# Indexer of a hybrid streaming step: key columns first, scores head by head between the later query products, memory keys and values last

## The chip, the cores and the metric

The kernel runs on one core of one Trainium2 chip. The metric is the device time of one execution in microseconds, the median of several runs. All arithmetic that counts is fp32; a product of two fp32 matrices is made as three passes on TensorE, with both operands split into a high and a low part.

## The reference, cut to what matters

One layer of an encoder over 1024 prompt rows and 64 sample rows, model width 1024. The part that the change touches is the indexer of the sparse attention and, beside it, the keys and values of the memory tokens:

```python
h = rms_norm(x, g_pre)                       # x: 1024 + 64 rows of 1024
p = h @ w_in                                 # among others: iq (8 heads x 64), ik (64), iw (8)
idx_logits = einsum('bthe,bse->bths', iq, ik) * IDX_DIM ** -0.5
score = einsum('bth,bths->bts', iw, relu(idx_logits))
score = where(admissible, score, -inf)       # keys up to the end of the query's chunk of 64
top_score, top_idx = lax.top_k(score, topk)  # 256 of up to 1024 keys; 80 of 320 for the sample rows
...
m = rms_norm(mem, g_mem)                     # 256 memory rows
mk, mv = m @ w_mk, m @ w_mv                  # 256 x 512 each, outputs of the step
```

Everything behind it (queries, keys, values, gating, the selection by score, attention, memory attention, the feed-forward part) stays as it is.

## The kernel before

The program is a chain of blocks. In each block every engine has its own instruction list, and semaphores order the lists against each other. A block ends for all five engines together: the first instruction of the next block waits on a barrier semaphore that names Pool, Activation, PE, DVE and SP.

The first block is `norm_inputs`. Eleven row tiles (8 of the prompt, 1 of the sample, 2 of the memory rows) are loaded, squared and summed on ScalarE, scaled on VectorE (L332), transposed on TensorE (L353), and split into a high part on ScalarE (L319) and a low part on VectorE (L341). Between the transposes TensorE already makes the first product of the next block, in nine parts.

The second block is `index_scores`. Weights come through `WeightStream`: SyncE loads 128x1024 tiles into a ring of two raw buffers (`load`, L141), ScalarE copies the high part (`split_hi`, L149) and GpSimd subtracts for the low part (`split_lo`, L155) into a ring of four slots. A load waits until the tile two before it is split, and `split_hi` waits until TensorE has used up the slot. The tiles are, before: four of query columns (two heads each), one of 72 key columns (64 of the key, 8 head weights), four of the memory keys' weights and four of the memory values'.

Query tile j goes, as a product of 72 matmuls, to three PSUM banks; ScalarE copies the high part (L432) and VectorE subtracts for the low part (L486), after which the banks are free. The key columns are copied to `i_ikr`, widened by the transposed cache keys, split into `i_ikh` and `i_ikl`, and transposed back for the output and the head weights `i_iws`.

The scores are made in 56 units: one unit is one row tile i of the seven in `SEL` (prompt tiles 2 to 7 with 384 to 1024 keys, and the sample rows with 320) and one head h. TensorE multiplies (L561, two matmuls for each half), ScalarE applies the relu in place in PSUM (L469), and VectorE multiplies with the head weight and adds to the running score in `mask` (L503 for the first head, L506 for the others). Before, the order is row tile by row tile with all eight heads in a row, so each VectorE addition waits for the one just before it, and three pairs of PSUM banks take turns.

The memory products are 4 x 24 matmuls of 512 columns (`mkv_matmul`, L533). Their results are copied to `i_mkv` (L460) and stored by SyncE. Behind these stores, on the same SyncE list, stand the loads of the four query weight tiles that the third block begins with, and GpSimd makes both parts of these four (`split_both`, L162 and L155) before it may leave the second block:

```python
for u in range(4):
    ...
    sync.wait_ge(mkv_done, u + 1)
    sync.dma_start(...)
for n, tile in enumerate(by_features(c.w_in[0], C_Q)):
    c.w.load(sync, NW + n, tile)
```

The third block, `project_select`, starts with TensorE's query and key products and VectorE's search for the 256th score.

## Time and profile before

| | |
|---|---|
| median of 3 runs | 1733.08 us (1729.17 to 1738.94) |
| profiled execution | 1734.82 us, of which the span of the profile is 1732.7 us |
| mean granted TensorE clock | 0.977 |
| busy share of the span | PE 93%, PEld 80%, DVE 52%, ACT 36%, POOL 28% |
| first block | 0 to 49.2 us |
| second block | 49.2 to 177.5 us |
| third block and all that follows | from 177.5 us |

Times below are microseconds from the start of the span. PE is TensorE's matmul, PEld its weight load, DVE is VectorE, ACT is ScalarE, POOL is GpSimd, SP is SyncE; L12 is line 12 of the kernel. A line of the timeline holds start, duration, engine, line, operation, output<-input, shapes, count, and in brackets the idle time of the engine before it with what ended it.

### The profile page before, as it was taken

How to read it: one execution, taken by the hardware profiler on the slowest of the kernel's cores; microseconds unless marked ns; L12 is line 12 of the kernel's file. 1: busy time of each engine (PE TensorE's matmuls, PEld its weight loads, DVE VectorE, ACT ScalarE, POOL GpSimd, SP SyncE). 2: the span in 40 equal slices, each digit the busy share in tenths (PEclk: the TensorE clock that was granted, in tenths of full speed). 3: DMA queues.
4: the chain of work that ended last, by engine and by line, in shares of the span. 5: the costliest groups of instructions: out<-in, count | busy, mean ns of one | idle time of the engine just before them, and what ended most of it. 6: DMA issues, size and time to landing. Idle time of an engine off the chain costs nothing. (4 is left out here: it accounts for less than half of the span.)

```text
span 1732.7 us, 23114 instructions
## 1 busy us (share of the span) xinstructions
PE 1606.3 (93%) x8523; PEld 1388.4 (80%) x8523; DVE 899.8 (52%) x1381; ACT 627.4 (36%) x1303; POOL 486.9 (28%) x335
## 2 busy tenths in 40 slices
PE   5989999999788879998999999999999999999995
PEld 5966999878566558787878888898888888988884
DVE  6238899896455555414573433334344333343438
ACT  5247576952566653223543111111111111111112
POOL 5133121136665423112024212221121222121216
PEclk9999999999899999998999999999999999999999
DMA  6122211111100033233042111111111111111106
GB/s 200 58 68 61 86 50 37 55 62 46 51 29 29 13 122 122 79 101 100 10 156 80 47 49 48 48 36 48 36 39 34 48 48 48 36 44 41 36 13 182
DMA packets 88198, 108.28 MB, mean 62 GB/s; under 512 B 6080, under 2 KB 65216, under 8 KB 88128
## 3 DMA queue, kind: packets, MB, share of 16 engines
q1 hardware_dynamic: 88128, 107.35, 20.0%
q8 instruction: 44, 0.72, 0.2%
q14 instruction: 26, 0.21, 0.0%
HBM read 88.05 MB, written 19.28 MB: 62 GB/s over the span
## 5 line engine op out<-in xcount | busy, mean ns | idle before, releaser
L155 POOL TENSOR_TENSOR w_lo_ring<-w_raw_ring,w_hi_ring 128x1024 fp32r<-128x1024 f32 (+1 forms) x97 | 237.4, 2458 | 812.3 <-ACT w_hi_ring L149 811.8
L2069 DVE TENSOR_TENSOR f_y<-f_y,ps 128x512 f32<-128x512 f32 (+1 forms) x288 | 195.6, 685 | 257.7 <-PE ps L200 257.7
L186 PE MATMUL ps<-hth,w_hi_ring 128*128 128x384 f32 (+2 forms) x1176 | 267.1, 330 | 4.3 <-PEq L1753 1.8
L186 PE MATMUL ps<-hth,w_lo_ring 128*128 128x384 f32 (+2 forms) x1176 | 265.9, 329 | 0.0
L186 PE MATMUL ps<-htl,w_hi_ring 128*128 128x384 f32 (+2 forms) x1176 | 265.8, 329 | 0.0
L200 PE MATMUL ps<-w_hi_ring,f_fh 128*128 128x512 f32 (+1 forms) x576 | 226.8, 394 | 18.8 <-DVE f_y L2069 18.8
L200 PE MATMUL ps<-w_hi_ring,f_fl 128*128 128x512 f32 (+1 forms) x576 | 224.7, 390 | 0.0
L200 PE MATMUL ps<-w_lo_ring,f_fh 128*128 128x512 f32 (+1 forms) x576 | 224.5, 390 | 0.0
L186 PEld LDWEIGHTS ps<-hth,w_hi_ring 128*128 128x128 f32 (+1 forms) x1176 | 202.7, 188 | 8.4 <-issue 5.3
L186 PEld LDWEIGHTS ps<-hth,w_lo_ring 128*128 128x128 f32 (+1 forms) x1176 | 202.3, 188 | 0.6
L186 PEld LDWEIGHTS ps<-htl,w_hi_ring 128*128 128x128 f32 (+1 forms) x1176 | 202.2, 188 | 0.6
L149 ACT ACTIVATE w_hi_ring<-w_raw_ring 128x1024 fp32r<-128x1024 f32 (+1 forms) x91 | 94.5, 1054 | 283.2 <-PE ps L200 265.1
L2055 DVE TENSOR_TENSOR f_sq<-f_relu 128x1088 f32<-128x1088 f32 x32 | 55.6, 1738 | 196.9 <-ACT f_relu L2026 196.9
L200 PEld LDWEIGHTS ps<-w_hi_ring,f_fh 128*128 128x128 f32 (+1 forms) x576 | 104.6, 182 | 51.7 <-DVE f_y L2069 27.4
L2026 ACT ACTIVATE f_relu<-ps 128x768 f32<-128x768 f32 x64 | 36.5, 622 | 281.6 <-PE ps L186 281.6
L200 PEld LDWEIGHTS ps<-w_lo_ring,f_fh 128*128 128x128 f32 (+1 forms) x576 | 104.7, 182 | 26.5
L200 PEld LDWEIGHTS ps<-w_hi_ring,f_fl 128*128 128x128 f32 (+1 forms) x576 | 104.8, 182 | 24.9
L1025 DVE TENSOR_SCALAR_CACHE_REDUCE p_junk<-mask,p_cand 128x512 uint8<-128x512 f32 (+3 forms) x132 | 117.1, 943 | 12.3 <-DVE p_bits L1049 12.0
L1354 DVE CUSTOM_DVE_ANT_0 h_s<-ps,mask 128x128 f32<-128x128 f32 (+8 forms) x72 | 52.2, 727 | 71.4 <-PE ps L1377 70.3
L824 ACT ACTIVATE p_act_junk<-mask,p_neg_t 128x384 int8<-128x384 int16 (+5 forms) x96 | 73.2, 771 | 7.2 <-DVE mask L1062 7.2
L1407 PE MATMUL ps<-ident,h_s 128*128 128x128 f32 (+2 forms) x312 | 51.3, 287 | 22.3 <-ACT h_rsum L1258 17.5
L2059 DVE TENSOR_TENSOR f_fl<-f_sq,f_fh 128x1088 fp32r<-128x1088 f32 x32 | 55.8, 1744 | 20.7 <-ACT f_fh L2033 20.7
(243 smaller groups left out, 2577.6 us busy)
## 6 DMA issues: line engine op xcount, KB each, us to landing
w_raw_ring<-in_w SPq DMA_DIRECT2D x64, 512.0 KB, 3.9
w_raw_ring<-in_w_in SPq DMA_DIRECT2D x24, 512.0 KB, 3.8
n_xin<-in_x_prompt SPq DMA_DIRECT2D x8, 512.0 KB, 6.0
w_raw_ring<-in_w_o SPq DMA_DIRECT2D x8, 512.0 KB, 3.7
oe_x<-in_x_prompt SPq DMA_DIRECT2D x8, 512.0 KB, 4.6
x<-oe_new SPq DMA_DIRECT2D x8, 512.0 KB, 5.3
me_x<-x SPq DMA_DIRECT2D x8, 512.0 KB, 4.1
x<-me_new SPq DMA_DIRECT2D x8, 512.0 KB, 5.0
```

What stands on the lines that cost most here:

```text
L149: act.activation(self.hi[:, slot, 0:width], self.raw[:, g % 2, 0:width], ACT.Copy).then_inc(self.hi_done, 1)
L155: pool.tensor_tensor(self.lo[:, slot, 0:width], self.raw[:, g % 2, 0:width], self.hi[:, slot, 0:width].bitcast(F32), ALU.subtract).then_in ...
L186: last = pe.matmul(c.ps[0:width, bank + b, 0:size], part[:, slot, k * width:(k + 1) * width], x[:, k, o:o + size], start=(k == 0 and n == ...
L200: last = pe.matmul(out, x[k], w[k], start=(k == 0 and n == 0), stop=(k == len(xh) - 1 and n == 2))
L824: act.activation(act_junk[0:r, j % 2, 0:n], act_scores(j, low), ACT.Sign, bias=neg_t[0:r, now, j:j + 1], accum_out=sums[0:r, j:j + 1]).the ...
L1025: dve.tensor_scalar(junk[0:P, j % 2, 0:LIM[t]], score(t), cand[:, j:j + 1].bitcast(F32), None, op, ALU.add, accum_out=count[:, j:j + 1]).t ...
L1354: dve.tensor_tensor_reduce(out=s.rearrange("p (b n) -> p b n", b=n), in0=ps[0:r, 2 * (g % 2):2 * (g % 2) + n, 0:LIM[i] // n], in1=c.mask[0 ...
L1407: last = pe.transpose(ps[0:k, 4 + q % 2, x * r:(x + 1) * r], sm[0:r, g % 3, j * P:j * P + k], c.ident[0:r, 0:r])
L2026: act.activation(dst, src, ACT.Relu).then_inc(relu_done, 1)
L2055: dve.tensor_tensor(sq[:, :], relu[:, :], relu[:, :], ALU.mult).then_inc(sq_done, 1)
L2059: dve.tensor_tensor(fl[:, s % 2, j, :], sq[:, :], fh[:, s % 2, j, :].bitcast(F32), ALU.subtract).then_inc(f_lo, 1)
L2069: dve.tensor_tensor(out, out, ps[0:r, u % 2, :], ALU.add).then_inc(y_added, 1)
```

## The change

The weights' order becomes: key columns, four query tiles, memory keys, memory values. The product made between the transposes of the first block is now that of the key columns (72 wide) instead of query tile 0. The second block then does the cache transposes, query tile 0, the transposes of the keys, query tile 1, and begins scores while query tile 2 is made: scores are ordered head by head (all seven row tiles of head 0, then of head 1, ...), two units behind each eighth of query tile 2's and 3's product. Scores take turns in two pairs of banks instead of three. The 96 memory products come last, six behind each unit from unit 34 on, with a PSUM bank and an SBUF buffer for each of the four results.

```diff
-    return 4 if j % 2 == 0 else 1
+IK_BANK = 4
+INDEX_WIDTHS = [KD * IKW] + [W] * 12
+def index_tiles(c):
+    return [c.w_in[0].rearrange("(k p) n -> p k n", p=P)[:, :, C_IK:C_IK + IKW]] + by_features(c.w_in[0], C_IQ) + by_rows(c.w_mk[0]) + by_rows(c.w_mv[0])
...
-                        last = gemm_features(c, pe, 0, IQ_BANK(0), blocks=(b, ), ks=(range(0, 3), range(3, 6), range(6, KD))[n % 3])
+                        last = gemm_features(c, pe, 0, IK_BANK, IKW, blocks=(b, ), ks=(range(0, 3), range(3, 6), range(6, KD))[n % 3])
...
-    mkv = m.put("i_mkv", [P, 2, 512])
+    mkv = m.put("i_mkv", [P, 4, 512])
...
-    units = [(i, h) for i in SEL for h in range(HEADS)]
-    MKV = 3 * KD
-    mkv_at = (4, 4 + MKV // 2)
+    units = [(i, h) for h in range(HEADS) for i in SEL]
+    US = len(SEL)
+    BEHIND_2, BEHIND_3 = 2 * US, 2 * US + 4
+    LATE = BEHIND_3 + 2 * KD
+    MKV = 8 * 12
+    SPREAD = 16
+    def iq_bank(j):
+        return 4 if j == 1 else 0
+    def score_bank(u):
+        return 3 + 2 * (u % 2)
+    MKV_BANK = [0, 1, 2, 7]
+    def mkv_before(u):
+        return MKV if u >= LATE + SPREAD else max(0, u - LATE) * MKV // SPREAD
...
             for u, (i, h) in enumerate(units):
+                if u == BEHIND_2:
+                    iq_part(2)
+                    split(7)
+                if u == LATE:
+                    iq_part(3)
+                    split(8)
                 r, n = rows_of(i), len(halves(LIM[i]))
                 act.wait_ge(qk_done, u + 1)
-                b = 1 + 2 * (u % 3)
+                b = score_bank(u)
                 s_ = ps[0:r, b:b + n, 0:LIM[i] // n]
                 act.activation(s_, s_, ACT.Relu).then_inc(relu_done, 1)
-                if u in (0, 2, 4, 6):
-                    split(9 + u // 2)
-                for v in range(2):
-                    if u == mkv_at[v] + MKV // 2 + 1:
-                        mkv_leave(2 + v)
+                for x in range(mkv_before(u) // 12, mkv_before(u + 1) // 12):
+                    if x < 4:
+                        split(9 + x)
+                    if x % 4 == 3:
+                        mkv_leave(x // 4 * 2)
+                        mkv_leave(x // 4 * 2 + 1)
...
-                    dve.wait_ge(score_done, u)
+                    dve.wait_ge(score_done, u - US + 1)
...
+            pe.wait_ge(cache_in, 16)
+            for b in range(2):
+                last = pe.transpose(ps[0:HD, 7, b * P:(b + 1) * P], cik[:, b, :], c.ident[:])
+            last.then_inc(ctr_done, 1)
+            iq_tile(0, range(KD))
...
+            iq_tile(1, range(KD))
+            u = 0
+            for k in range(KD):
+                iq_tile(2, range(k, k + 1))
+                if k:
+                    for _ in range(2):
+                        scores(u)
+                        u += 1
+            while u < BEHIND_3:
+                scores(u)
+                u += 1
+            for k in range(KD):
+                iq_tile(3, range(k, k + 1))
+                for _ in range(2):
+                    scores(u)
+                    u += 1
+            while u < len(units):
+                scores(u)
+                u += 1
+                if u == LATE + 1:
+                    pe.wait_ge(iq_lo, 16)
+                for g in range(mkv_before(u - 1), mkv_before(u)):
+                    mkv_matmul(g)
```

In `scores(u)` TensorE waits from the third unit on until `score_done` says that the unit two before it has been added.

The instruction lists show three places. First TensorE's list where the second block begins in the changed kernel (L579 is the transpose of the cache keys, L186 a product of query tile 0):

```order
L277 UNCONDITIONAL_BRANCH
L533 UNCONDITIONAL_BRANCH [waits barrier_Pool_Activation_PE_DVE_SP_release]
L579 MATMUL ps<-ident,i_cik 64x128 [waits i_cache_in]
L579 MATMUL ps<-ident,i_cik 64x128
L186 MATMUL ps<-hth,w_hi_ring 128x384 [waits w_lo_done,w_hi_done]
```

Before, the two cache transposes stood behind query tile 3; now they are the block's first work, and wait for a load that is issued when the block begins.

Second TensorE's list of the changed kernel around unit 34, the first unit behind query tile 3 (L550 are score matmuls, L572 memory products):

```order
L550 MATMUL ps<-i_ikh,i_iq 64x320 [waits i_score_done]
L550 MATMUL ps<-i_ikl,i_iq 64x320
L572 MATMUL ps<-w_hi_ring,mth 128x512 [waits w_lo_done,w_hi_done,i_iq_lo]
L572 MATMUL ps<-w_hi_ring,mtl 128x512
L572 MATMUL ps<-w_lo_ring,mth 128x512
L572 MATMUL ps<-w_hi_ring,mth 128x512
L572 MATMUL ps<-w_hi_ring,mtl 128x512
L572 MATMUL ps<-w_lo_ring,mth 128x512
L550 MATMUL ps<-i_ikh,i_iq 128x384 [waits i_score_done]
L550 MATMUL ps<-i_ikl,i_iq 128x384
```

The first memory product waits for the low parts of query tile 3, whose banks it takes; six memory products stand between two units.

Third ScalarE's list, where the last two memory results leave PSUM. Before (L460 copies a result to `i_mkv`, L469 is a unit's relu):

```order
L469 ACTIVATE ps<-ps 128x2x384 [waits i_qk_done] x6
L460 ACTIVATE i_mkv<-ps 128x512 [waits i_mkv_out1,w_used]
L469 ACTIVATE ps<-ps 128x2x384 [waits i_qk_done] x2
L469 ACTIVATE ps<-ps 128x2x448 [waits i_qk_done] x8
L469 ACTIVATE ps<-ps 128x1024 [waits i_qk_done] x8
L469 ACTIVATE ps<-ps 64x320 [waits i_qk_done] x8
L393 UNCONDITIONAL_BRANCH
```

And of the change (L471 copies the results, L484 is a unit's relu):

```order
L484 ACTIVATE ps<-ps 128x384 [waits i_qk_done]
L471 ACTIVATE i_mkv<-ps 128x512 [waits w_used] x2
L484 ACTIVATE ps<-ps 128x512 [waits i_qk_done]
L484 ACTIVATE ps<-ps 128x2x320 [waits i_qk_done]
L484 ACTIVATE ps<-ps 128x2x384 [waits i_qk_done]
L484 ACTIVATE ps<-ps 128x2x448 [waits i_qk_done]
L484 ACTIVATE ps<-ps 128x1024 [waits i_qk_done]
L484 ACTIVATE ps<-ps 64x320 [waits i_qk_done]
L411 UNCONDITIONAL_BRANCH
```

Before, 26 units stood behind the last copy; now 6 do. What waits for this copy is the same in both: SyncE's last store, and behind it the four query weight loads. GpSimd's list behind them (before; the changed one reads the same):

```order
L162 CAST w_hi_ring<-w_raw_ring 128x1024 [waits w_loaded1,w_used]
L155 TENSOR_TENSOR w_lo_ring<-w_raw_ring,w_hi_ring 128x1024 [waits w_hi_done]
L162 CAST w_hi_ring<-w_raw_ring 128x1024 [waits w_loaded0]
L155 TENSOR_TENSOR w_lo_ring<-w_raw_ring,w_hi_ring 128x1024 [waits w_hi_done]
L162 CAST w_hi_ring<-w_raw_ring 128x1024 [waits w_loaded1]
L155 TENSOR_TENSOR w_lo_ring<-w_raw_ring,w_hi_ring 128x1024 [waits w_hi_done]
L162 CAST w_hi_ring<-w_raw_ring 128x1024 [waits w_loaded0]
L155 TENSOR_TENSOR w_lo_ring<-w_raw_ring,w_hi_ring 128x1024 [waits w_hi_done]
```

No row of it moves; what moves is the moment at which its first load may be issued.

## Rows read from the trace of the kernel before

**Rows 1.** Busy time by stretch: PE, PEld, DVE, ACT, POOL, granted clock, DMA share, GB/s.
```profile
111.00:128.00 17.00, 11.64 (x38) 8.75 (x39) 7.29 (x13) 9.65 (x17) 9.46 (x4) 0.80 0.35 109
...
160.00:172.00 12.00, 9.43 (x33) 5.09 (x32) 11.16 (x10) 8.78 (x10) 6.82 (x4) 1.00 0.17 45
...
178.00:292.00 114.00, 114.00 (x689) 113.99 (x688) 103.56 (x252) 75.40 (x226) 23.38 (x10) 1.00 0.21 61
```

**Rows 2.** Timeline of DVE, PE and SP where the second block ends.
```profile
172.78 4.42 DVE L506 SCALAR_TENSOR_TENSOR mask<-ps,i_iws,mask 64x320 f32<-64x320 f32 x7
177.56 0.48 DVE L988 MEMSET mask<- 64x64 f32 x6 [0.36 <-PEq L393]
...
177.67 0.73 PE L186 MATMUL ps<-hth,w_hi_ring 128*128 128x384 f32 x3 [1.57 <-PEq L393]
```

**Rows 3.** Timeline of ACT, SP and POOL: last memory result to last query weight.
```profile
147.67 0.60 ACT L460 ACTIVATE i_mkv<-ps 128x512 f32<-128x512 f32 x1
...
148.72 11.59 SPq L141 DMA_DIRECT2D w_raw_ring<-in_w_in  x4
...
164.92 2.39 POOL L155 TENSOR_TENSOR w_lo_ring<-w_raw_ring,w_hi_ring 128x1024 fp32r<-128x1024 f32 x1
```

**Rows 4.** Timeline of POOL and DVE in the first block, and the key tile's low part.
```profile
14.41 2.35 POOL L155 TENSOR_TENSOR w_lo_ring<-w_raw_ring,w_hi_ring 128x1024 fp32r<-128x1024 f32 x1 [0.37 <-ACT w_hi_ring L149]
54.48 1.44 POOL L155 TENSOR_TENSOR w_lo_ring<-w_raw_ring,w_hi_ring 128x576 fp32r<-128x576 f32 x1 [10.10 <-ACT w_hi_ring L149]
...
14.56 3.28 DVE L332 SCALAR_TENSOR_TENSOR n_xn<-n_xin,n_rs,n_g 128x1024 f32<-128x1024 f32 x1
18.89 1.27 DVE L332 SCALAR_TENSOR_TENSOR n_xn<-n_xin,n_rs,n_g 128x1024 f32<-128x1024 f32 x1
```

**Rows 5.** Where the second block begins: SP, PE; and the cache load's time to landing.
```profile
49.21 0.38 SPq L396 DMA_DIRECT2D i_cik<-in_cache_idx_k  x1
49.41 0.73 PE L186 MATMUL ps<-hth,w_hi_ring 128*128 128x384 f32 x3 [0.59 <-PEq L273]
...
DMA to landing us min/median/max: 1.8/1.8/1.8
```

**Rows 6.** Timeline of ACT and DVE where query tiles leave PSUM.
```profile
61.67 2.28 ACT L432 ACTIVATE i_iq<-ps 64x768 fp32r<-64x768 f32 x4 [7.27 <-PE ps L186]
63.98 1.06 ACT L149 ACTIVATE w_hi_ring<-w_raw_ring 128x1024 fp32r<-128x1024 f32 x1
73.67 2.28 ACT L432 ACTIVATE i_iq<-ps 64x768 fp32r<-64x768 f32 x4 [8.63 <-PE ps L186]
...
62.51 2.75 DVE L486 TENSOR_TENSOR i_iq<-ps,i_iq 64x768 fp32r<-64x768 f32 x4 [9.70 <-ACT i_iq L432]
```

**Rows 7.** Timeline of PE and ACT in one unit of 1024 keys.
```profile
165.34 0.50 PE L561 MATMUL ps<-i_ikh,i_iq 128*128 128x512 f32 x1 [0.19 <-DVE mask L506]
...
166.57 1.01 ACT L469 ACTIVATE ps<-ps 128x1024 f32<-128x1024 f32 x1 [0.38 <-PE ps L561]
```

**Rows 8.** Groups by shape: VectorE's addition of a unit of 1024 keys.
```profile
L506 DVE SCALAR_TENSOR_TENSOR mask<-ps,i_iws,mask 128x1024 f32<-128x1024 f32 x7 | 9.0, 1283 | 0.7
```

**Rows 9.** Timeline of PE: two units of 384 keys, and two memory products in a row.
```profile
111.03 0.44 PE L561 MATMUL ps<-i_ikh,i_iq 128*128 128x384 f32 x1 [0.90 <-ACT i_ikn L451]
...
113.10 0.44 PE L561 MATMUL ps<-i_ikh,i_iq 128*128 128x384 f32 x1 [0.76 <-DVE mask L503]
...
97.53 0.39 PE L533 MATMUL ps<-w_hi_ring,mth 128*128 128x512 f32 x1
97.76 0.39 PE L533 MATMUL ps<-w_hi_ring,mtl 128*128 128x512 f32 x1
```

**Rows 10.** Timeline of PE behind its longest wait in the block.
```profile
122.04 0.79 PE L561 MATMUL ps<-i_ikh,i_iq 128*128 128x512 f32 x1 [3.07 <-DVE mask L506]
122.63 0.63 PE L561 MATMUL ps<-i_ikl,i_iq 128*128 128x512 f32 x1
...
128.66 0.39 PE L561 MATMUL ps<-i_ikh,i_iq 128*128 128x512 f32 x1
```

145 lines of the change are left out of this document (69 added, 76 removed).

## Prediction

> **What bounds the kernel now.** I read the busy time by stretch first, then the timelines of all engines at the ends of the second block, then the stretch between. Behind the second block TensorE is busy for all of the 114 us from 178 on [rows 1]. So what comes later is set by when that block ends, and a change in the second block moves the end of the kernel one for one. The block ends at 177.2 with VectorE's last addition; PE, idle for 1.57 us, and DVE go on together at 177.56 to 177.67 [rows 2], as the barrier in the instruction lists demands. From 160 to 172 DVE is busy for 11.16 of 12 us [rows 1]: the end of the block is DVE's additions, at 1.28 us for a unit of 1024 keys [rows 8], and TensorE waits there. GpSimd is not late: its last low part, of query weight 3, ends at 164.92 + 2.39 = 167.3, that is 9.9 us before the block's end [rows 3]. But look at what it waits for. The last memory result leaves PSUM at 147.67 + 0.60 = 148.27, SyncE issues the first query weight load at 148.72, and GpSimd is through with the four tiles 19.0 us after 148.27 [rows 3]. This chain of load, copy and subtraction, four times through two raw buffers, is a fixed 19.0 us from the last memory result on, and the block can't end before it. Before, 9.9 us of cover lie over it.
>
> **The change, part by part.** All times are on the clock of the trace before.
>
> *First block.* The product made there has as many matmuls and streamed columns as before, so I give it the same time. The tile is 72 wide: GpSimd's low part takes 1.44 instead of 2.35 us [rows 4]. Before, the scaling of row tile 2 on VectorE takes 3.28 us beside it, against 1.27 us for the next one alone [rows 4]: it ends at 17.84, 1.08 us behind GpSimd's 16.76. If VectorE waits for GpSimd's end, the shorter operation gives back about 1.1 us (0.9 of length, and an earlier start because ScalarE's copy is shorter too), and the chain of scaling, transpose and copy carries it to the block's end. If the 3.28 us were a fixed price of running beside GpSimd, it would give nothing. I take 1.1, bounds 0 and 1.2. The Trainium skill, page "SBUF — State Buffer", section "Who interferes with whom", says that such a pair fully blocks and the loser waits out the other's whole instruction; by it the sum keeps the 1.1 us, by the other reading it would be 1.1 us higher. The trace fits the rule.
>
> *Begin of the second block.* TensorE's first work is now the transpose of the cache keys. Their load is issued at 49.21 and lands 1.8 us later [rows 5], so TensorE starts at about 51.1 instead of 49.41: 1.7 us of new wait. Query tile 0 follows, 12.0 us (ScalarE's copies behind two tiles stand at 61.67 and 73.67 [rows 6]), to 63.4. Key transposes 0.8, query tile 1 to 76.2. The copies and low parts of tile 0 are covered by this. Two eighths of tile 2 (1.5 us each) bring TensorE to 79.2, and scores begin.
>
> *What a unit costs.* On TensorE, 0.23 us for a matmul of 512 columns [rows 9]; by columns a unit of 384 to 1024 keys takes 0.35, 0.46, 0.59, 0.69, 0.80 and 0.92 us, the sample unit 0.30: 4.1 us a head. With two pairs of banks TensorE may begin unit u only when unit u-2 is added. That loop is read directly for 384 keys: 113.10 - 111.03 = 2.07 us [rows 9]. For 1024 keys: 1.23 us from TensorE's start to ScalarE's, 1.01 for the relu [rows 7], 1.28 for the addition [rows 8], 0.1 for two hand-overs: 3.6 us. The others lie between. VectorE no longer waits for its own last addition, but it isn't the limit here.
>
> *Units 0 to 13 inside tile 2* (79.2 on). Work is 6 x 1.5 + 8.2 = 17.2 us. A pair (one eighth plus two units, 2.3 to 3.2 us) mostly covers the loop; where 896 and 1024 are followed by the short 320 and 384 it doesn't, 1.0 us each time; with unit 1's wait for tile 1's low parts 1.7 us in all. TensorE is at 98.1.
>
> *Units 14 to 17.* ScalarE copies tile 2 (2.28 us), splits a weight (1.06 us) and only then does the relu of unit 14; VectorE's low parts take 2.75 us beside it [rows 6]. Nothing stands in TensorE's list to fill this but units that need these relus. Followed hand over hand: unit 14 starts at 100.35 (unit 12, of 1024 keys, added), 16 at 104.05, 17 at 104.75. Work 2.1 us, waits 5.2: 105.45.
>
> *Units 18 to 33 inside tile 3.* 12.0 + 9.9 us of work, 2.1 of waits as above: 129.5.
>
> *Tile 3 leaves PSUM.* Unit 34 waits for unit 32 (131.05). The memory products need tile 3's banks, so they wait for all its low parts: relu 33 to 130.85, copies to 133.1, low parts, which VectorE begins behind addition 33, to 135.0. That is 5.5 us with 0.3 of work in it.
>
> *Units 35 to 49 with the 96 memory products.* 96 x 0.23 = 22.1 and 8.5 for the units: 30.6 us, to 165.6. Here TensorE is the limit (two periods of 1.96 us exceed the loop), and weights arrive in time, though the last by little. The last two results are copied by 165.6 + 0.3 + 1.1 = 167.0.
>
> *Clock.* TensorE's granted clock is 0.80 in 111 to 128 [rows 1]: behind a wait of 3.07 us at 122.04 a matmul of 512 columns takes 0.63 us, and 0.39 again at 128.66 [rows 10]; for 6 us the engine ran at 1.2 instead of 2.4 GHz. Before, this cost little, since additions were the limit. The change makes two such waits, at 98 to 104 and at 129.5 to 135, and TensorE is the limit behind both. Six slow microseconds lose 3 us of work; behind the second I count 3, behind the first 2 (part of it falls into waits): 5 us. Bounds: nothing, and 9 if the 2.3 us at the block's begin and the pair waits slow it as well. What speaks against the change on a page: the Trainium skill, "TensorE: Matmul & The Clock Gate", section "Loop structure matters more than you think", wants matmuls back to back and the PSUM copies beside them, not waits between; by the rule the 5 us stand, without it the sum would be 5 us lower.
>
> *The end.* The last memory result leaves at 167.0 - 1.1 + 5 = 170.9 instead of 148.27. VectorE has six units left, about 8.4 us by half their loops, and is done at about 180. GpSimd's 19.0 us start at 170.9: 189.9. The barrier waits for the later: 189.9 - 177.2 = 12.7 us more. Moving the last copy from 26 units ahead of the end to 6 ahead takes the cover from the query weights, and the block ends in 10 us in which only SyncE's loads and GpSimd work. The four stores still land long before. Sum on the profiled execution: 1734.8 + 12.7 = 1747.5 us; it lies 1.7 us above the median of the runs, so I forecast 1746. The unknown terms span 189.9 - 5 - 0.1 to 189.9 + 4 + 1.1, and the hand-followed waits may be off by 3 either way.
>
> **Rivals.**
> *The tail stays hidden, no change.* The same 14.5 us of waits that I followed from unit to unit might be half as long. If the last memory result left by 158 instead of 170.9, GpSimd would be through by 177 and the block would end as before, with the additions. For it: TensorE's bare work from 51.1 to that point is only 101 us, so with no waits and no slow clock the result would leave at 152.4 and GpSimd be through at 171.4, and this kernel would even gain. Against it: both tile hand-overs are two copies in series on one engine, whose durations the trace has. Time 1730 to 1740. 0.18.
> *Faster.* Scores start 32 us earlier (79.2 instead of 111.03 [rows 9]), and addition no longer waits on addition. If the waits were nearly nothing, additions would be done by 165 and the block end at 171 with GpSimd's tail: 1734 - 6 and the 1.1 of the first block, 1726. It decides where the waits fall under 3 us together. 0.05.
> *Clock at the low level throughout.* If the pairs' small waits keep TensorE at 1.2 GHz over tiles 2 and 3, matmul work of 46 us there takes up to twice as long, less the waits that it fills. For half of it slow: some 12 us more, 1758. Against it: from 160 to 172 PE is busy 9.43 of 12 us at full clock [rows 1], less densely than it would be here. 0.09.
> *The forecast*, GpSimd's query weights end the block 5 to 19 us later than it ends now: 0.68, with its own range 1738 to 1753.
>
> **How the numbers follow.** Half a per cent, 8.7 us, is about what a measurement of this kernel tells from no change. The forecast's range lies mostly above it: 0.61 of 0.68 is slower; with the clock rival slower is 0.70. Same has 0.07 of the forecast and most of the first rival: 0.24. Faster 0.06. The range 1737 to 1754 leaves out the faster rival, most of the clock rival and part of the first.
>
> **What would show it.** In the changed kernel's timeline: PE's first work of the second block at about 50, its wait ended by the cache load; scores from about 78; PE idle twice for 3 to 5 us between query tiles, and the granted clock under 1 behind them; the last copy to `i_mkv` near 171; DVE's last addition near 180; POOL's last low part of a query weight near 190 and PE's first matmul of the third block right behind it, its wait ended by the barrier. From there on all as before, shifted. I am wrong if DVE's last addition is within 1 us of the block's end, if PE's waits in the block sum to under 8 us, or if a later block has another length.

## The result, and the profile after

The changed kernel takes 1750.14 us (median of 4 runs, 1748.57 to 1754.62); beside it the kernel before took 1731.74 us (4 runs, 1729.17 to 1738.94). The ratio is 1.0097 with a 95% interval of 1.0070 to 1.0125: slower. A later comparison of the same two kernels, 6 runs against 17, gives 1.0085 (1.0065 to 1.0104). The forecast was 1746, range 1737 to 1754, slower at 0.70.

The profiled execution of the changed kernel has a span of 1746.4 us, 13.7 more than before. The third block now begins at 189.78 instead of 177.56 us: 12.2 of the 13.7. The other 1.5 us lie in the blocks behind.

The first view is the end of the block in the timeline of the changed kernel (it answers to [rows 2, 3]); behind the count stands the idle time of the engine and what ended it.

```profile
168.58 1.09 ACT L471 ACTIVATE i_mkv<-ps 128x512 f32<-128x512 f32 x2 [0.92 <-PE ps L572]
169.21 1.52 SPq L423 DMA_DIRECT2D o_mvp<-i_mkv  x2
170.83 11.77 SPq L141 DMA_DIRECT2D w_raw_ring<-in_w_in  x4
175.30 1.04 POOL L162 CAST w_hi_ring<-w_raw_ring 128x1024 fp32r<-128x1024 f32 x1 [18.64 <-DMA w_raw_ring<-in_w_in]
176.19 1.73 DVE L530 SCALAR_TENSOR_TENSOR mask<-ps,i_iws,mask 128x1024 f32<-128x1024 f32 x2 [1.20 <-ACT ps L484]
187.05 2.34 POOL L155 TENSOR_TENSOR w_lo_ring<-w_raw_ring,w_hi_ring 128x1024 fp32r<-128x1024 f32 x1
189.78 0.48 DVE L1032 MEMSET mask<- 64x64 f32 x6 [11.86 <-PEq L411]
189.89 1.24 PE L186 MATMUL ps<-hth,w_hi_ring 128*128 128x384 f32 x3 [14.34 <-PEq L411]
```

The last memory result is copied by 169.67. SyncE issues the two stores, then the four query weight loads; GpSimd begins at 175.30 and is through at 189.39, which is 19.7 us behind the copy. VectorE had been done since 177.92 and stands idle for 11.86 us, TensorE for 14.34. Their wait is put down to the barrier, and the only engine with work up to the barrier is GpSimd.

The second view is the same kernel's PE timeline at the two places where a query tile leaves PSUM.

```profile
98.43 0.41 PE L550 MATMUL ps<-i_ikh,i_iq 128*128 128x384 f32 x1 [2.22 <-DVE mask L530]
...
102.22 0.64 PE L550 MATMUL ps<-i_ikh,i_iq 128*128 128x320 f32 x1 [2.69 <-DVE mask L530]
...
130.93 0.36 PE L550 MATMUL ps<-i_ikh,i_iq 128*64 128x320 f32 x1 [1.25 <-DVE mask L530]
...
134.90 0.80 PE L572 MATMUL ps<-w_hi_ring,mth 128*128 128x512 f32 x1 [3.47 <-DVE i_iq L502]
135.50 0.63 PE L572 MATMUL ps<-w_hi_ring,mtl 128*128 128x512 f32 x1
135.93 0.63 PE L572 MATMUL ps<-w_lo_ring,mth 128*128 128x512 f32 x1
...
140.80 0.39 PE L550 MATMUL ps<-i_ikh,i_iq 128*128 128x512 f32 x1
141.03 0.40 PE L550 MATMUL ps<-i_ikl,i_iq 128*128 128x512 f32 x1
```

The waits come in two pairs, of 4.9 and 4.7 us together. Behind the second, matmuls of 512 columns start 0.43 us apart (135.50 to 135.93) until about 140.6, and 0.23 apart from 140.80 on. The third view gives the busy time by stretch of the same kernel: PE, PEld, DVE, ACT, POOL, granted clock, DMA share, GB/s.

```profile
98.00:106.00 8.00, 4.87 (x17) 4.38 (x18) 5.81 (x10) 4.95 (x8) 2.36 (x1) 0.61 0.17 65
106.00:131.00 25.00, 22.38 (x122) 20.31 (x121) 14.10 (x17) 11.80 (x17) 0.00 (x0) 0.99 0.00 1
131.00:137.00 6.00, 2.53 (x7) 1.83 (x8) 4.33 (x6) 3.35 (x6) 2.36 (x1) 0.74 0.00 0
137.00:170.00 33.00, 32.59 (x144) 27.19 (x143) 12.83 (x15) 16.33 (x24) 9.62 (x4) 0.94 0.25 73
...
180.00:191.00 11.00, 1.11 (x4) 1.14 (x5) 1.08 (x11) 0.00 (x0) 8.87 (x5) 0.50 0.35 97
```

TensorE is at 1.2 GHz for part of the stretch behind each pair of waits and back at 2.4 GHz between them (0.99). In 137 to 170 it is busy 32.59 of 33 us: here it is the limit. From 180 to 191 GpSimd is busy and hardly anything else is.

### The profile page after: what moved, and what is told of

The parts are those of the page before. It is cut to its first block and busy times, and to the rows that moved or that the text cites. A ratio compares the mean times of both kernels' runs of the same rounds, so it can differ in the third digit from the quotient of the medians.

```text
span 1746.4 us, 23114 instructions
## 1 busy us (share of the span) xinstructions
PE 1602.6 (92%) x8523; PEld 1392.3 (80%) x8523; DVE 900.2 (52%) x1381; ACT 627.6 (36%) x1303; POOL 487.5 (28%) x335
## 5 line engine op out<-in xcount | busy, mean ns | idle before, releaser
L186 PE MATMUL ps<-hth,w_hi_ring 128*128 128x384 f32 (+3 forms) x1176 | 268.4, 332 | 16.5 <-PEq L411 14.3
L186 PE MATMUL ps<-htl,w_hi_ring 128*128 128x384 f32 (+3 forms) x1176 | 267.2, 331 | 0.0
L186 PE MATMUL ps<-hth,w_lo_ring 128*128 128x384 f32 (+3 forms) x1176 | 266.7, 330 | 0.0
L200 PE MATMUL ps<-w_hi_ring,f_fh 128*128 128x512 f32 (+1 forms) x576 | 226.8, 394 | 18.7 <-DVE f_y L2113 18.7
L186 PEld LDWEIGHTS ps<-hth,w_hi_ring 128*128 128x128 f32 (+1 forms) x1176 | 203.6, 189 | 20.5 <-issue 17.1
L186 PEld LDWEIGHTS ps<-hth,w_lo_ring 128*128 128x128 f32 (+1 forms) x1176 | 202.7, 189 | 0.8
L186 PEld LDWEIGHTS ps<-htl,w_hi_ring 128*128 128x128 f32 (+1 forms) x1176 | 202.7, 189 | 0.5
L2099 DVE TENSOR_TENSOR f_sq<-f_relu 128x1088 f32<-128x1088 f32 x32 | 55.6, 1737 | 196.9 <-ACT f_relu L2070 196.9
```

What stands on the lines that cost most here:

```text
L186: last = pe.matmul(c.ps[0:width, bank + b, 0:size], part[:, slot, k * width:(k + 1) * width], x[:, k, o:o + size], start=(k == 0 and n == ...
L200: last = pe.matmul(out, x[k], w[k], start=(k == 0 and n == 0), stop=(k == len(xh) - 1 and n == 2))
L2099: dve.tensor_tensor(sq[:, :], relu[:, :], relu[:, :], ALU.mult).then_inc(sq_done, 1)
```

## The experiments

In the texts on record the theories are worded anew for each run. In short: the **tail theory** is that of the prediction, that the block ends with GpSimd's query weights, a fixed time behind the last memory result. Its rivals are that VectorE's additions or the scores end the block, that a delay of the second block is not passed on one for one, and that something of the change acts on the blocks behind it, or that the chip itself makes these longer or shorter from execution to execution. "Block end" is the start of VectorE's first instruction of the third block.

**The tail, taken out of the end.** The four query weights are loaded ahead of the last two stores, and in the order in which slots of the ring come free (1, 2, 3, 0); nothing else is touched.

```diff
             for u in range(4):
+                if u == 2:
+                    for n, q in enumerate((1, 2, 3, 0)):
+                        c.w.load(sync, NW + n, by_features(c.w_in[0], C_Q)[q])
                 ...
-            for n, tile in enumerate(by_features(c.w_in[0], C_Q)):
-                c.w.load(sync, NW + n, tile)
...
-            c.w.wait_used(pool, NW)
-            for n in range(AHEAD):
-                c.w.split_both(pool, NW + n, n)
+            for n, q in enumerate((1, 2, 3, 0)):
+                c.w.wait_used(pool, NW - 3 + n)
+                c.w.split_both(pool, NW + n, q)
```

> The four query weight tiles of the third block are loaded and split in the order 1, 2, 3, 0, each as soon as the memory products have used up its slot, instead of all four behind the last memory result. Theory A (the second block ends late only because GpSimd's chain of query weights starts at the last memory result and takes 19.7 us): the last memory result still leaves PSUM near 169.7, GpSimd is through by about 173 to 175, the block ends with VectorE's last addition at 178, 11.4 us earlier than in the changed kernel; TensorE no longer stands idle for 14 us and starts the third block at full clock, 1.4 us more. Time 12 to 13 us below the changed kernel, within 0.3 per cent of the kernel before. Theory B (TensorE's own waits inside the block set the time, the tail only fills what would be lost anyhow): at most 2 us below the changed kernel.

Measured: 1742.07 us (6 runs, 1739.5 to 1744.68) beside 1733.54 of before, ratio 1.0055 (1.0037 to 1.0074). The timeline of this kernel at the block's end:

```profile
155.62 11.73 SPq L141 DMA_DIRECT2D w_raw_ring<-in_w_in  x4
168.58 1.09 ACT L472 ACTIVATE i_mkv<-ps 128x512 f32<-128x512 f32 x2 [0.92 <-PE ps L573]
171.91 2.37 POOL L155 TENSOR_TENSOR w_lo_ring<-w_raw_ring,w_hi_ring 128x1024 fp32r<-128x1024 f32 x1
178.25 0.48 DVE L1033 MEMSET mask<- 64x64 f32 x6 [0.36 <-PEq L411]
```

The last memory result leaves PSUM at the same moment as in the changed kernel, 168.58, but the block ends at 178.25: 11.5 us earlier, with VectorE, which waits 0.36 us. GpSimd's last low part ends at 174.28 (171.91 + 2.37). So the tail theory holds for the block. The total is 8 us under the changed kernel's, where 12 to 13 were expected, and still 8.5 us over before, although the block end is only 0.7 to 3.4 us later than in two traces of before (177.56 and, below, 174.86). That difference is the subject of the last experiments.

**The loads alone.** Only the first two query weights are loaded ahead of the last two stores; GpSimd still waits for all slots.

```diff
             for u in range(4):
+                if u == 2:
+                    for n in range(2):
+                        c.w.load(sync, NW + n, by_features(c.w_in[0], C_Q)[n])
                 ...
-            for n, tile in enumerate(by_features(c.w_in[0], C_Q)):
-                c.w.load(sync, NW + n, tile)
+            for n in range(2, 4):
+                c.w.load(sync, NW + n, by_features(c.w_in[0], C_Q)[n])
```

> Only the first two query weight loads are moved ahead of the last two stores on SyncE's list; GpSimd still waits for the last memory product before it touches any of the four. Theory A: the first copy of a query weight begins near 168.7 instead of 175.3, the third and fourth load are issued when the first and second tile are split, and GpSimd is through near 182.8 instead of 189.4: 6 to 7 us less, and VectorE's last addition stays at 178. Theory B: at most 2 us less.

Measured in one run: 1745.68 us, block end 184.64. GpSimd's first copy starts at 170.11, released by TensorE's last memory product in place of a load, and its last low part ends at 184.3. GpSimd's four copies and subtractions and the loads between them take 14.1 us here (170.11 to 184.25), as in the changed kernel (175.30 to 189.39). From the end of the last memory copy (171.17) to their end it is 13.1 us instead of 19.7. Of the 6.6 us between, 5.6 are the first load's way behind the copy and the two stores (169.67 to 175.30 in the changed kernel), and 1.1 come from GpSimd's start ahead of the copy's end. The last result is 1.5 us later than in the changed kernel, though nothing ahead of it was edited. The busy time by stretch where the second block begins shows why, in the changed kernel (first row) and in this one:

```profile
47.00:55.00 8.00, 5.66 (x35) 5.56 (x35) 0.24 (x1) 3.55 (x6) 1.25 (x1) 1.00 0.50 140
...
47.00:55.00 8.00, 5.68 (x27) 5.64 (x27) 0.18 (x1) 3.94 (x7) 1.68 (x1) 0.79 0.49 140
```

TensorE is busy for the same time, but at a granted clock of 0.79 instead of 1.00 it gets through fewer matmuls. The clock of this stretch is also 0.79 with the early tail, in the second trace of the changed kernel and with the pair of the first block, and 1.00 in the two experiments that follow.

**The cache keys loaded in the first block.** `i_cik` is loaded by SyncE behind the row tiles of the first block.

```diff
 # norm_inputs, and the same line in index_scores for i_cik and i_cache_in
+    cik, cache_in = c.cik_early
...
 # norm_inputs, sync, behind the loads of the row tiles
+            sync.dma_start(cik[:], c.cache_idx_k[0, 0].rearrange("(b p) e -> p b e", p=P)).then_inc(cache_in, 16)
 # index_scores, sync
-            sync.dma_start(cik[:], c.cache_idx_k[0, 0].rearrange("(b p) e -> p b e", p=P)).then_inc(cache_in, 16)
```

> Only the cache keys' load is moved, from the first place of the second block to the end of the first block's loads, so that TensorE needn't wait 2.3 us for it. If the block is one chain from TensorE's first product to GpSimd's last low part, everything behind moves by 1.8 us: last memory result at 167.9, block end at 187.6. Rival: the later hand-overs between engines absorb it, and the block ends within 0.5 us of 189.4.

Measured in one run: 1745.19 us, block end 186.37, last memory result 165.45 + 1.09, which is 3.1 us earlier. TensorE's 2.3 us for the load have become 0.4 us of its sequencer. Of the 3.1 us, the smaller wait explains 1.9, and 0.6 more lie ahead of the block (its first issue by SyncE is at 46.92 instead of 47.51). From TensorE's first work in the block to the last memory result it is 118.6 us here and 119.1 in the changed kernel, both at a clock of 1.00 in 47 to 55; in the four traces at 0.79 it is 119.9, 120.0, 120.7 and 120.7. So the wait is carried to the last result in full, and of more there is no proof. The block end moved by 3.4 us, as the chain behind the copy took 19.4 instead of 19.7.

**The tile hand-overs filled.** 18 of the 96 memory products (six each of three weights) are put into the waits behind query tiles 2 and 3, the other 78 are spread behind 13 units, and the first result's bank becomes 7, so that it needs no bank of a query tile. `SPLIT_AT` and `DONE_AT` tell ScalarE where the weights are now split and the results copied.

```diff
-    MKV = 8 * 12
-    SPREAD = 16
+    EARLY = [(x, i) for x in range(3) for i in range(6)]
+    REST = [(x, i) for x in range(8) for i in range(12) if x > 2 or i >= 6]
+    DONE_AT = [6, 12, 18, 30, 42, 54, 66, 78]
+    MKV = len(REST)
+    SPREAD = 13
+    SPLIT_AT = {LATE + 1: 9, LATE + 3: 10, LATE + 5: 11, LATE + 7: 12}
-    MKV_BANK = [0, 1, 2, 7]
+    MKV_BANK = [7, 0, 1, 2]
...
             while u < BEHIND_3:
+                if u in (BEHIND_2, BEHIND_2 + 2):
+                    for x, i in EARLY[3 * (u - BEHIND_2):3 * (u - BEHIND_2) + 6]:
+                        mkv_matmul(x, i)
...
                 if u == LATE + 1:
+                    for x, i in EARLY[12:]:
+                        mkv_matmul(x, i)
                     pe.wait_ge(iq_lo, 16)
...
```

> 18 of the 96 memory products (one result's first three quarters, in bank 7) are put where TensorE waits while a query tile leaves PSUM: six ahead of unit 14, six ahead of unit 16, six behind unit 34; the other 78 follow in 13 portions of six. The tail behind the last memory result is left as it is. If TensorE's waits and the low clock behind them are what makes the last result late: the granted clock stays near 1 in 98 to 106 and in 135 to 141, and the last result leaves 4.1 us earlier for the moved work and up to 4.5 us more for the clock, at 161 to 165.5; the block ends 19.7 us behind that, at 181 to 185. Rival: the clock falls anyway, since waits of 1 to 2 us remain; then 4 us less and no more. By theory B additions set the end, and since they wait for the same hand-overs the block's end moves by under 2 us.

Measured in one run: 1744.25 us, block end 180.21. The timeline of ACT, and the busy time of the two stretches behind the hand-overs in this kernel:

```profile
159.88 1.09 ACT L475 ACTIVATE i_mkv<-ps 128x512 f32<-128x512 f32 x2 [0.48 <-PE ps L575]
```

```profile
98.00:106.00 8.00, 6.16 (x31) 5.32 (x32) 6.71 (x10) 5.03 (x9) 2.37 (x1) 1.00 0.19 62
...
134.00:144.00 10.00, 10.00 (x42) 8.45 (x41) 2.91 (x4) 4.57 (x7) 4.82 (x3) 0.84 0.33 107
```

The PE timeline of this kernel at the four waits, and behind the last of them:

```profile
98.51 0.41 PE L554 MATMUL ps<-i_ikh,i_iq 128*128 128x384 f32 x1 [0.82 <-DVE mask L534]
...
102.30 0.42 PE L554 MATMUL ps<-i_ikh,i_iq 128*128 128x320 f32 x1 [1.33 <-DVE mask L534]
...
129.06 0.36 PE L554 MATMUL ps<-i_ikh,i_iq 128*64 128x320 f32 x1 [1.25 <-DVE mask L534]
...
133.03 0.51 PE L575 MATMUL ps<-w_hi_ring,mth 128*128 128x512 f32 x1 [2.08 <-DVE i_iq L506]
...
133.86 0.63 PE L575 MATMUL ps<-w_hi_ring,mth 128*128 128x512 f32 x1
134.29 0.63 PE L575 MATMUL ps<-w_hi_ring,mtl 128*128 128x512 f32 x1
...
137.35 0.39 PE L575 MATMUL ps<-w_hi_ring,mtl 128*128 128x512 f32 x1
137.58 0.39 PE L575 MATMUL ps<-w_lo_ring,mth 128*128 128x512 f32 x1
```

The last result is 8.7 us earlier, and three things share this. The 18 products that now lie in waits are 18 x 0.23 = 4.1 us; the four waits sum to 5.5 us instead of 9.6. With 13 portions in place of 16, three score units that stood ahead of the last product now stand behind it (nine instead of six), which is 1.6 us by the prediction's prices for 1024, 320 and 384 keys. That leaves 3.0 us for the clock, and the rows agree. Behind tile 2 TensorE no longer falls to 1.2 GHz (1.00 in place of 0.61), which gives back 2.0 us. Behind tile 3 matmuls start 0.43 us apart from 133.86 to about 137.1 only, where in the changed kernel it was from 134.90 to about 140.6: 1.1 us less of low clock, and some 1.5 us that remain. So the price of the clock in the changed kernel was about 4.6 us. The block end moved by 9.6 us, 0.9 more than the last result, since the chain behind the copy took 18.9 us here.

**All three.** Query weights early, cache keys early and waits filled, in one kernel.

> Early query weights, early cache load and filled waits together. The last memory result leaves at 161.0 - 3.1 = 157.9 and GpSimd isn't the end any more; VectorE's last addition ends at 174.5 - 3.1 = 171.4, so the third block begins near 171.8, 5.8 us before the kernel before. Theory C: behind the block 1555 to 1562 us, time 1729 to 1736, ratio 0.997 to 1.002. Theory D with the lengths that the variants had (1559 to 1562): 1733 to 1736, ratio 0.999 to 1.002.

Measured: 1733.87 us (12 runs, 1727.94 to 1739.06) beside 1734.38, ratio 0.9994 (0.9981 to 1.0007). The block ends at 172.56 with VectorE (GpSimd is through at 166.59), 2.3 to 5.0 us earlier than in the two traces of before, but the median is the same.

**The products spread further.** The same kernel with the 78 products behind 18 units instead of 13.

```diff
-    SPREAD = 13
+    SPREAD = 18
```

> All three edits together as before (query weights early, cache load early, waits filled), and the remaining 78 memory products spread behind 18 of the late units in place of 13. With 13, the last nine units stand bare: they are limited by the loop through two pairs of banks at about 1.4 us each, while their TensorE work is some 0.6 us. Theory (the bare units at the end are what is left of the loop's price): with products between 18 units fewer units are bare, the block ends at 167 us (165.5 to 168.5) in place of 172.6, and the last memory result leaves PSUM at about 163, so that GpSimd and the stores are through before it. With what follows the second block at 1556 to 1562 us as in the runs so far the median is 1726 to 1731, ratio to before 0.995 to 0.998. Rival: VectorE's additions, not the bare loops, set the end, since 56 units take the same sum on VectorE; then the end stays at 171 to 173 and the ratio at 0.999 to 1.000.

Measured: 1731.54 us (12 runs, 1724.61 to 1736.71) beside 1734.92, ratio 0.9978 (0.9961 to 0.9994). The timeline of this kernel at the block's end:

```profile
161.52 1.09 ACT L477 ACTIVATE i_mkv<-ps 128x512 f32<-128x512 f32 x2 [0.47 <-PE ps L577]
...
166.69 1.73 DVE L536 SCALAR_TENSOR_TENSOR mask<-ps,i_iws,mask 128x1024 f32<-128x1024 f32 x2 [1.27 <-ACT ps L490]
168.79 0.48 DVE L1042 MEMSET mask<- 64x64 f32 x6 [0.36 <-PEq L417]
```

The block ends 3.8 us earlier than with 13 units. That is less than the 5.6 us that were expected, and just outside the bound of 4.1; what follows the block took 1565.2 us in this trace, outside the 1556 to 1562. The rival left the end at 171 to 173, so most of it was set by the bare units, and not by the additions. This is the best version of the study: it beats the changed kernel by 1.1%, and the kernel before by 0.2%, which the interval only just tells from nothing, though its block ends 6 to 9 us earlier than before.

**The pair in the first block.** In the changed kernel GpSimd's low part of the key tile is made over 1024 columns again; the 448 more are zeros that nobody reads.

```diff
+    fill_done = sem("n_fill_done")
...
+            pool.memset(c.w.raw[:, 0, KD * IKW:W], 0.0).then_inc(fill_done, 1)
+            pool.memset(c.w.hi[:, 0, KD * IKW:W].bitcast(F32), 0.0).then_inc(fill_done, 1)
+            pool.wait_ge(fill_done, 2)
...
-                    c.w.split_lo(pool, lo_at.index(t), lo_at.index(t), width=INDEX_WIDTHS[lo_at.index(t)])
+                    c.w.split_lo(pool, lo_at.index(t), lo_at.index(t))
```

> The changed kernel with one edit in its first block: GpSimd's low part of the key tile is made over 1024 columns again in place of 576 (the 448 more are zeros and nobody reads them); the weight itself stays 72 wide. Theory (VectorE's scaling of row tile 2 waits for the end of the GpSimd instruction beside it): that scaling goes from 1.97 back to about 2.9 us, and the second block's first SyncE issue from 47.5 to 48.4 (48.2 to 48.8), so that most of what the first block gained comes from this pair. Rival (the gain of 1.7 us came from ScalarE's shorter copy of the weight, or from loads that land earlier): the issue stays at 47.3 to 47.8 though the GpSimd instruction takes 2.35 us again. Block end some 0.9 us later than 189.5 by the first, as in the changed kernel by the second.

Measured in one run: 1750.72 us, block end 191.32. The timeline of POOL, DVE and SP, first of the changed kernel, then of this one:

```profile
14.08 1.42 POOL L155 TENSOR_TENSOR w_lo_ring<-w_raw_ring,w_hi_ring 128x576 fp32r<-128x576 f32 x1 [0.45 <-ACT w_hi_ring L149]
14.60 1.97 DVE L336 SCALAR_TENSOR_TENSOR n_xn<-n_xin,n_rs,n_g 128x1024 f32<-128x1024 f32 x1
...
47.51 0.38 SPq L414 DMA_DIRECT2D i_cik<-in_cache_idx_k  x1
```

```profile
13.64 2.35 POOL L155 TENSOR_TENSOR w_lo_ring<-w_raw_ring,w_hi_ring 128x1024 fp32r<-128x1024 f32 x1
14.15 2.92 DVE L340 SCALAR_TENSOR_TENSOR n_xn<-n_xin,n_rs,n_g 128x1024 f32<-128x1024 f32 x1
...
47.92 0.38 SPq L418 DMA_DIRECT2D i_cik<-in_cache_idx_k  x1
```

The scaling is 2.92 us long again. It ends 1.08 us behind GpSimd's instruction here (17.07 and 15.99), 1.07 in the changed kernel (16.57 and 15.50), and 1.08 before (the prediction's own difference from [rows 4]): VectorE's end follows GpSimd's end, wherever VectorE began. The issue at 47.92 is under the 48.2 that was expected, but the first row tile arrives at a different moment in each trace. From VectorE's first scaling to that issue it is 38.5 and 38.2 us in two traces of the changed kernel (9.00 to 47.51, 8.18 to 46.41), 39.5 here (8.41 to 47.92), and 40.5 and 40.3 before (8.73 to 49.21, 8.57 to 48.85). So the pair is worth 1.0 to 1.3 us of a gain of about 2.0 us. What gives the rest was not tried; ScalarE's copy of the key tile's high part, which takes 0.67 us in place of 1.05, stayed short in this run.

**A pure delay.** The kernel before, with VectorE writing a spare tile behind its last addition: once for 0.59 us, or eleven times.

```diff
+    pad = m.put("i_pad", [P, 1024])
+    pad_done = sem("i_pad_done")
...
+            for x in range(11):      # 1 in the short form, 640 columns wide
+                if x:
+                    dve.wait_ge(pad_done, x)
+                dve.memset(pad[:, 0:1024], 0.0).then_inc(pad_done, 1)
```

> The kernel before with 11 VectorE instructions of about 1.1 us on an unused tile behind the last score: the second block ends some 12 us later, with TensorE idle, as in the changed kernel, and nothing else is touched. Theory A: this reproduces the changed kernel: block end at 189 to 190, the third block 1.4 to 1.7 us longer since TensorE starts it at the low clock, and a time 13 to 18 us above the kernel before, ratio 1.0075 to 1.0105. Theory B: the delay of a wait at the block's end isn't what the change costs, and it differs from the changed kernel by more than 4 us.

> The kernel before with one VectorE instruction of about 0.6 us on an unused tile behind the last score, so that the third block begins where it does with the early query weights, at 178.2. Theory C: the attention block may take 187 to 190 us here as well, and the time lies up to 6 us above the kernel before although only 0.6 us of work is added. Theory D: 0.6 us more in all, and the surplus of the early query weights over the kernel before is a matter of their own second block.

> The kernel before, unchanged, for a second trace. Behind the second block it took 1555.1 us, of which the attention block 183.1; the changed kernel took 1556.6 and 187.9 there, and the three variants with a shorter second block 1558.9 to 1561.8 and 187.4 to 190.4, with the same instruction lists. Theory C (how TensorE's clock falls in the attention block depends on when that block begins, and differs from one execution to the next): this second trace shows an attention block unlike 183.1, anywhere from 183 to 190. Theory D (the length is fixed by the program): 183.1 again to within 0.5.

Measured: the long form 1747.19 us (4 runs, 1745.82 to 1753.08), ratio 1.0073 (1.0057 to 1.0090), block end 187.43; the short one 1735.69 (10 runs), ratio 1.0010 (0.9997 to 1.0023), block end 175.51; before itself, profiled once more, 1733.9 us with a span of 1731.8 and a block end of 174.86. The long form's PE timeline where the third block begins:

```profile
187.54 1.25 PE L186 MATMUL ps<-hth,w_hi_ring 128*128 128x384 f32 x3 [14.55 <-PEq L395]
188.59 1.11 PE L186 MATMUL ps<-htl,w_hi_ring 128*128 128x384 f32 x3
189.50 1.11 PE L186 MATMUL ps<-hth,w_lo_ring 128*128 128x384 f32 x3
```

Which block end of before is the usual one? From TensorE's first product in the block to VectorE's last addition it is 127.8 us in the trace that the prediction was read from, and 125.4, 125.5 and 125.5 us in the second trace and the two padded ones, whose lists are the same up to there. The wait of 3.07 us of [rows 10] is 1.01, 0.99 and 0.74 us in those three; here it is in the second trace's PE timeline:

```profile
121.20 0.50 PE L561 MATMUL ps<-i_ikh,i_iq 128*128 128x512 f32 x1 [1.01 <-DVE mask L506]
```

So 174.86 is the better measure of before. A delay of 12.6 us against it (187.43 - 174.86), with nothing else changed, costs 0.73%, or 12.6 us (9.9 to 15.6 by the interval). The changed kernel's block ends 14.2 and 14.9 us behind it and costs 0.85 and 0.97%, or 14.7 and 16.8 us. Against the padded kernel its block ends 1.6 to 2.4 us later, and its median is 2.9 us higher (1750.08 and 1750.14 against 1747.19). So the delay of the block's end is nearly all of the result; up to 2 us are left for anything else. The short form adds 0.65 us to the block's end and 1.3 us to the median, and by its interval the latter can't be told from nothing.

**The changed kernel again.**

> The changed kernel once more, nothing edited, for a second trace and a tighter ratio. The block end is set by a chain and repeats: 188.5 to 190.5 us. What follows the second block repeats only within some us if the granted clock there differs from execution to execution: attention block 183 to 190 us in place of 187.9, all that follows 1553 to 1562 us. If instead something of the change acted on the later blocks, attention would stand at 187.9 again within 0.5 us and all that follows at 1556.6 within 1. Ratio 1.007 to 1.0125 by either.

Measured: 1750.08 us (6 runs, 1746.03 to 1752.85), ratio 1.0085, span 1748.7, block end 189.01. The block end repeats to 0.8 us. The attention block stands at 187.7, but all that follows the second block took 1559.6 us, 3 more than in the first trace, so it does differ between executions of one kernel, as the next table shows.

The table holds the time from block to block, from the first load that SyncE issues in each, in us; "feed-forward" ends with SyncE's last store, 3.3 us ahead of the span's end, which the last column includes. All instruction lists from the third block on are the same in all these kernels.

| kernel | third block begins | third | attention | mix | memory | feed-forward | all from the third on |
|---|---|---|---|---|---|---|---|
| before | 177.6 | 276.7 | 183.1 | 173.5 | 114.7 | 803.8 | 1555.1 |
| before, again | 174.9 | 278.5 | 187.9 | 171.7 | 111.5 | 804.0 | 1556.9 |
| changed | 189.8 | 278.4 | 187.9 | 171.8 | 111.4 | 803.8 | 1556.6 |
| changed, again | 189.1 | 278.4 | 187.7 | 171.6 | 114.4 | 804.1 | 1559.6 |
| pure delay, long | 187.5 | 278.1 | 187.9 | 175.5 | 114.7 | 804.2 | 1563.8 |
| tail early | 178.3 | 278.1 | 188.8 | 171.6 | 114.5 | 803.7 | 1560.0 |
| all three | 172.6 | 278.1 | 188.9 | 171.8 | 114.3 | 803.8 | 1560.3 |
| spread further | 168.8 | 277.9 | 190.3 | 174.9 | 114.6 | 804.2 | 1565.2 |
| pure delay, short | 175.6 | 278.2 | 186.9 | 174.8 | 114.7 | 803.8 | 1561.8 |
| loads alone | 184.7 | 278.4 | 187.4 | 171.5 | 114.5 | 803.8 | 1558.9 |
| cache keys early | 186.4 | 278.5 | 188.0 | 171.6 | 111.5 | 803.8 | 1556.7 |
| waits filled | 180.3 | 278.0 | 190.4 | 171.7 | 114.5 | 803.9 | 1561.8 |
| pair in the first block | 191.4 | 278.5 | 187.9 | 171.8 | 111.4 | 804.2 | 1557.2 |

The attention block alone in two traces of one and the same kernel, before (first fence) and before again (second), as busy time by stretch; the second row of each is the same 10 us of the block, and the last row of the second fence is its PE timeline where the third block begins:

```profile
454.30:637.36 183.06, 156.22 (x991) 111.51 (x992) 97.69 (x244) 118.43 (x284) 90.71 (x40) 0.95 0.12 36
484.30:494.30 10.00, 9.22 (x63) 6.79 (x64) 5.64 (x17) 7.34 (x20) 3.63 (x3) 1.00 0.17 52
```

```profile
453.41:641.29 187.88, 159.30 (x987) 114.84 (x988) 97.40 (x244) 118.57 (x284) 90.71 (x40) 0.92 0.11 35
483.41:493.41 10.00, 8.00 (x38) 7.07 (x40) 5.59 (x16) 5.44 (x13) 3.62 (x3) 0.66 0.16 52
...
174.97 1.24 PE L186 MATMUL ps<-hth,w_hi_ring 128*128 128x384 f32 x3 [1.56 <-PEq L393]
```

The same work takes 183.06 or 187.88 us, at a mean granted clock of 0.95 or 0.92; VectorE, ScalarE and GpSimd are busy for the same time in both. The changed kernel's attention block (187.9, clock 0.92, the same 10 us at 0.66) is not longer than that of the kernel before in its second trace. So the 4.8 us by which it exceeds the first trace of before need not be the change's doing: of the thirteen traces of the table, that first one alone has an attention block under 186 us.

## Why the prediction was right, step by step

*First block.* Forecast 1.1 us, measured 1.7 between the two profiled executions and about 2.0 when each is counted from its first scaling. The mechanism was right: VectorE's end follows GpSimd's by 1.07 to 1.08 us in three traces, with GpSimd's instruction at 1024 or 576 columns, and widening GpSimd's instruction again takes 1.0 to 1.3 us back. By the rule of the Trainium skill, page "SBUF — State Buffer", section "Who interferes with whom", the loser of such a pair waits for the other's whole instruction; the traces agree. The term was under-sized by 0.6 to 0.9 us, by something that the prediction took as unchanged.

*Begin of the block.* Forecast 1.7 us of new wait; the trace has 2.34 us of idle time where 0.59 stood before [rows 5], which is 1.75 more, and loading the keys earlier removed 1.9. The forecast put TensorE's start at 51.1 - 1.1 = 50.0, and it came at 49.45. The first score matmul starts at 77.30; the forecast was 79.2 - 1.1 = 78.1.

*Tile hand-overs.* Forecast 5.2 and 5.5 us, of which the trace has 4.9 and 4.7 as idle time of TensorE. Unit 14 starts at 98.43 (100.35 - 1.1 = 99.25 was forecast). The first memory product starts at 134.90; by the steps it was 135.05 - 1.1 + 2 for the clock = 135.95.

*The clock.* Forecast 5 us, bounds 0 and 9. From the rows, behind tile 3, matmuls run at 0.43 instead of 0.23 us from 134.90 to about 140.6, 5.7 us of which 2.6 are lost; behind tile 2, from 102.22 to about 106.5, 2.0. That is 4.6 together. Filling the waits gave back about 3.0 of it and left some 1.5. Both agree with the 5 us. The rival of a low clock throughout fell: 0.99 in 106 to 131.

*The end.* The last result was forecast for 170.9 and came at 169.67. The additions were forecast for about 180 and were done at 177.92, 8.25 us behind the last result, where the forecast had 8.4; the rest of the difference is the earlier result and rounding up. The tail was put at 19.0 and took 19.7, and the hand-over to the third block 0.4 more, which the forecast left out. These errors offset each other, by luck: 189.9 forecast, 189.78 measured. The tail isn't quite fixed: from the copy's end to GpSimd's it is 18.7 and 19.0 us in the two traces of before and 18.9 to 19.7 in five with the changed order. That GpSimd and not VectorE ends the block is shown by the early loads (11.5 us back, last result unmoved).

*The rivals.* "The tail stays hidden" needed the result out by 158 and the 14.5 us of waits half as long; from TensorE's first work in the block to its last product (49.45 to 168.15) it is idle for 12.0 us, and the low clock was there in full. It comes true when they are filled and the tail is moved: then the end is 172.56 and the time that of before. "Faster" was priced at 1726 with a block end at 171; the kernel that spreads the products further ends the block at 168.8 and takes 1731.5. That price had the wrong base: it took the gain from the block end of 177.2, and in three of four traces of that list it is 174.1 to 174.5.

*What was off.* The forecast before rounding was 1745.8, 4.3 us low, and most of this is in the last line of the sum. Within the two profiled executions the block's delay was forecast as 12.7 and was 12.2 us, and the blocks behind took 1.5 us more where nothing was forecast. The other 3.3 us are the step from the profiled execution to the median: the forecast took 1.7 us off for it, and the changed kernel's own median lies 1.6 above its profiled execution. The 1.7 us were a property of the one profiled execution of before. That execution is an unusual one in two ways that partly cancel: its second block is 2.3 us longer than in three other traces of the same lists, and its later blocks are the shortest seen (1555.1 in the table). Against the usual block end of before the delay is 14.2 to 14.9 us, so the close hit of 12.7 is in part luck. The test that the prediction set itself, "if a later block has another length", was met (187.9 against 183.1) and turned out to be no test: a second trace of the kernel before has the same 187.9.

*What stays open.* The time behind the second block runs from 1555.1 to 1565.2 us in the thirteen traces, and not in the order of the block's end: it is 1563.8 for the long delay and 1561.8 for the short one. Median span less block end uses all runs: 1732.3 - 174.9 = 1557.4 for before, 1558.0 for both delays, 1558.7 for the changed kernel, 1740.0 - 178.3 = 1562 for the early tail, 1559 for all three and 1561 for the products spread further. The last two are near enough to the first that their intervals allow the block's whole gain: spreading further won 6.1 us in the block and 3.4 in the median, with 1.0 to 6.8 by its interval. The early tail isn't: its block ends 3.4 us behind before's and its median is 6.4 to 12.8 us higher by the interval. What gives it 3 us or more behind the block wasn't found; in its trace the attention block takes 188.8 us, one of the longer ones.

## What to carry to other kernels

A block that ends for all engines together ends with the slowest chain, so before work is moved towards its end, follow what hangs behind it on every queue: here the last memory result carried two stores, four loads and eight GpSimd instructions, 19.7 us in one chain, whose cover was 26 units before and 6 after. When TensorE must wait, give it work from elsewhere in the block: 18 products moved into waits gave 4.1 us for themselves and 3.0 for the clock. And take two traces of each kernel, of the one before above all, before a difference of under 5 us in an unchanged block is believed.

## What the runs showed of the hardware

One program's identical blocks took different times in different executions, by where TensorE's granted clock fell: the attention block 183.1 or 187.9 us for the kernel before, the memory block 111.4 or 114.4 us for the changed kernel, the scores' block up to the last addition 125.4 or 127.8 us for the kernel before. The low clock at the third block's beginning, in which groups of three matmuls of 384 columns start 0.91 us apart (188.59 and 189.50 in the delayed kernel) instead of 0.50 for about 3 to 5.5 us, was there in the changed kernel, in the pure delay and in one of two traces of the kernel before (row 174.97 above, 1.24 us for a group, against 0.73 in [rows 2]), so the wait ahead of it doesn't decide it alone: 1.56 us of idle time stood ahead of the low clock in that trace, and 1.57 ahead of the full clock in the other. Across 12 executions of the kernel with the products spread further, spans ran from 1722.5 to 1734.6 us, and the mean granted clock from 0.981 down to 0.968.
